# Block 2's matmuls in whole fp32 instead of three products of split operands

## What was changed

The weights of block 2 up to `mix_out` move from the list of split halves to that of whole ones, so they go through `w_whole`, and their products are single fp32 matmuls. The normed input and the retention's output are turned into `h_whole` in fp32, two of four pairs by ACT and two by DVE. The recurrence's gates read the convolved input where DVE wrote it (`h_rows`), the recurrence's output is written to `y_whole` by the multiplication that makes it, and `mix_out` reads the merged features in `rows`. The upper and lower parts of these sources are no longer made. The feed-forward part stays split; its first two halves are split ahead of its norm, as block 2's first two were.

```diff
@@ -74,11 +74,12 @@
 
 
 
+
 WHOLE = (both(["kv0", "b_q", "b_k", "m_qg0", "b_v"] + L0_FILL) + out_halves(0)
-         + both(["kv1", "d_q", "dkv1", "dkv2", "cmp_w1", "m_qg1"] + L1_FILL) + out_halves(1))
-HALVES = (both(["x_lru0", "x_lru1", "r_q", "r_k", "y_lru0", "y_lru1", "lru_w", "r_v0", "r_v1", "g_ret0", "g_ret1"]
-                 + MIX_ORDER + ["mix_out0", "mix_out1"])
-          + both([f"{n}{i}" for i in range(FFN_STEPS) for n in ("up_g", "up_v")][0:2])
+         + both(["kv1", "d_q", "dkv1", "dkv2", "cmp_w1", "m_qg1"] + L1_FILL) + out_halves(1)
+         + both(["x_lru0", "x_lru1", "r_q", "r_k", "y_lru0", "y_lru1", "lru_w", "r_v0", "r_v1", "g_ret0", "g_ret1"]
+                + MIX_ORDER + ["mix_out0", "mix_out1"]))
+HALVES = (both([f"{n}{i}" for i in range(FFN_STEPS) for n in ("up_g", "up_v")][0:2])
           + [h for i in range(1, FFN_STEPS) for h in both([f"up_g{i}", f"up_v{i}", f"down{i - 1}"])]
           + both([f"down{FFN_STEPS - 1}"]))
 
@@ -299,6 +300,9 @@
 
             return rows[:, f // 4, c0 + S * (f % 4):c0 + S * (f % 4 + 1)]
 
+        def tile_of_rows(base, f):
+            return base[:, f // 4, S * (f % 4):S * (f % 4 + 1)]
+
         def pair_of(c0, i):
             return rows[:, i // 2, c0 + 512 * (i % 2):c0 + 512 * (i % 2 + 1)]
 
@@ -311,12 +315,10 @@
         whole_landed = [sem(f"whole_landed{i}") for i in range(WHOLE_SLOTS)]
         w_hi_ready = sem("w_hi_ready")
         w_lo_ready = sem("w_lo_ready")
-        SRC = ([f"x2_{j}" for j in range(4)] + ["xc", "lru_y"] + [f"ret_y{j}" for j in range(4)]
-               + [f"mix{i}" for i in range(4)]
-               + [f"x3_{j}" for j in range(4)] + [f"ffn{j}" for j in range(2 * FFN_STEPS)])
+        SRC = ([f"x3_{j}" for j in range(4)] + [f"ffn{j}" for j in range(2 * FFN_STEPS)])
         src_full = Milestones(sem("src_full"), ["cmp", "xc", "lru_y"] + [f"mix{i}" for i in range(4)]
                               + [f"ffn{j}" for j in range(2 * FFN_STEPS)])
-        src_lo = Milestones(sem("src_lo"), src_full.names[1:])
+        src_lo = Milestones(sem("src_lo"), [f"ffn{j}" for j in range(2 * FFN_STEPS)])
         src_hi = Milestones(sem("src_hi"), SRC)
         proj = Ring([sem(f"proj_full{i}") for i in range(2)], [sem(f"proj_free{i}") for i in range(2)], proj_names())
         xpose = Ring([sem(f"xpose_full{i}") for i in range(2)], [sem(f"xpose_free{i}") for i in range(2)],
@@ -465,7 +467,7 @@
                 for t in range(T):
                     for k in range(KT):
                         mm = products(psum[:, PROJ_BANK + proj.slot((name, half)), t * HC:t * HC + cols],
-                                      pick(src, slice(None), k, slice(t * P, (t + 1) * P)),
+                                      src(k, t) if callable(src) else pick(src, slice(None), k, slice(t * P, (t + 1) * P)),
                                       pick(w, slice(None), k, slice(0, cols)), k == 0, k == KT - 1)
                         if t == T - 1 and k == KT - 1:
                             fill(proj, mm, (name, half))
@@ -765,17 +767,17 @@
                     for _ in features_piece(name, half, src):
                         pass
 
-            project_features("x_lru0", h_t)
-            project_features("x_lru1", h_t)
-            project("r_q", h_t)
-            project("r_k", h_t)
-            project_features("y_lru0", h_t)
-            project_features("y_lru1", h_t)
+            project_features("x_lru0", h_whole)
+            project_features("x_lru1", h_whole)
+            project("r_q", h_whole)
+            project("r_k", h_whole)
+            project_features("y_lru0", h_whole)
+            project_features("y_lru1", h_whole)
             for c, name in enumerate(("rq", "rk")):
                 normed.wait(pe, name)
                 for j in range(2):
                     turn_pair(f"{name}{j}", lambda a, t: rows[:, t, c * 512 + (2 * j + a) * P:c * 512 + (2 * j + a + 1) * P])
-            src_lo.wait(pe, "xc")
+            src_full.wait(pe, "xc")
             begin(("lru_w", 0))
             begin(("lru_w", 1))
             lru_w = [[part.rearrange("p (b k) j -> p b k j", b=4) for part in half_view(("lru_w", c))] for c in range(2)]
@@ -788,12 +790,11 @@
                         for k in range(2):
                             mm = products(bank[:, j * S:(j + 1) * S],
                                           pick(lru_w[c], slice(None), b, k, slice(j * P, (j + 1) * P)),
-                                          pick(y_t, slice(None), 2 * b + k, slice(None)), k == 0, k == 1)
+                                          [tile_of_rows(h_rows, 2 * b + k)], k == 0, k == 1)
                     fill(proj, mm, use)
-                    proj.after[use] -= 1
                     ends(("lru_w", c), *full_value(proj, use))
-            project("r_v0", h_t)
-            project("r_v1", h_t)
+            project("r_v0", h_whole)
+            project("r_v1", h_whole)
             turned(pe, "rq0", "rq1", "rk0", "rk1")
             chunk_read(pe, "r_v0")
             chunk_read(pe, "r_v1")
@@ -824,22 +825,23 @@
                 retention_values(h)
                 if h == 1:
 
-                    project("g_ret0", h_t)
-            project("g_ret1", h_t)
+                    project("g_ret0", h_whole)
+            project("g_ret1", h_whole)
             for name in MIX_ORDER[0:4]:
-                project_features(name, h_t)
+                project_features(name, h_whole)
             normed.wait(pe, "g_ret")
             for j in range(4):
                 turn_pair(f"ret_y{j}", lambda a, t: h_rows[:, t, (2 * j + a) * P:(2 * j + a + 1) * P])
-            src_lo.wait(pe, "lru_y")
-            project_features("lru_o0", y_t)
-            project_features("lru_o1", y_t)
+            src_full.wait(pe, "lru_y")
+            project_features("lru_o0", y_whole)
+            project_features("lru_o1", y_whole)
             turned(pe, "ret_y2", "ret_y3")
-            project_features("ret_o0", h_t)
-            project_features("ret_o1", h_t)
-            src_lo.wait(pe, "mix3")
-            project("mix_out0", y_t)
-            project("mix_out1", y_t)
+            project_features("ret_o0", h_whole)
+            project_features("ret_o1", h_whole)
+            src_full.wait(pe, "mix3")
+            mixed = lambda k, t: [tile_of(1024, k)[:, t * P:(t + 1) * P]]
+            project("mix_out0", mixed)
+            project("mix_out1", mixed)
 
             normed.wait(pe, "x3")
             for j in range(4):
@@ -1101,11 +1103,10 @@
             act.dma_start(late, late_d).then_inc(loaded["late"], 16)
             source("ya1_0", y_whole[0][:, 0:2, :], 0.25)
 
-            split_to(LEAD)
             x_ready.wait(act, "x2")
             square_sums("x2", x)
             act.wait_ge(loaded["late"], 16)
-            sources_hi("x2_", h_t, L("norm1"))
+            even_sources("x2_", h_whole[0], L("norm1"))
 
             def copy_features(name, c0, i0, func=ACT.Copy):
                 for half in range(2):
@@ -1121,7 +1122,6 @@
             copy_features("x_lru1", 3072, 2)
             copy_chunk("r_q", rows[:, :, 0:512])
             copy_chunk("r_k", rows[:, :, 512:1024])
-            upper("xc", y_t[0][:, :, :], h_rows[:, :, :].rearrange("p t (k s) -> p (t k) s", s=S))
             copy_features("y_lru0", 2048, 0, ACT.Gelu_apprx_tanh)
             copy_features("y_lru1", 2048, 2, ACT.Gelu_apprx_tanh)
             act.wait_ge(lru_coef, 1)
@@ -1152,9 +1152,7 @@
             act.wait_ge(lru_ratio, 1)
             nc.scalar.activation(rows[:, :, 3072:4096], rows[:, :, 3072:4096], ACT.Sqrt, scale=0.25).then_inc(lru_root, 1)
             act.wait_ge(lru_root, 1)
-            upper("lru_y", y_t[0][:, :, :], h_rows[:, :, :].rearrange("p t (k s) -> p (t k) s", s=S))
-
-            src_lo.wait(act, "lru_y")
+            src_full.wait(act, "lru_y")
             for h in range(RET_HEADS):
                 arrive(xpose, ("ret", h))
                 for t in range(T):
@@ -1184,13 +1182,9 @@
                             tile_of((1024, 2048)[c], f), bank_of(use)[:, a * S:(a + 1) * S], ACT.Tanh,
                             scale=0.5, bias=half_bias[:, (2 + c) * KT + f:(2 + c) * KT + f + 1])
                     proj.freed(ins, use, act)
-            for j in range(4):
-                source_hi(f"ret_y{j}", h_t[0][:, 2 * j:2 * j + 2, :], L("ret_gn")[:, 2 * j:2 * j + 2])
-            for i in range(4):
-                split_to(proj.after[(f"ret_o{i // 2}", i % 2)] + LEAD)
-                upper(f"mix{i}", y_t[0][:, 2 * i:2 * i + 2, :].rearrange("p k s -> p (k s)"), pair_of(1024, i))
-
-            split_to(proj.after[("mix_out1", 1)] + LEAD)
+            even_sources("ret_y", h_whole[0], L("ret_gn"))
+
+            split_to(LEAD)
             x_ready.wait(act, "x3")
             square_sums("x3", x)
             sources_hi("x3_", h_t, L("norm2"))
@@ -1650,9 +1644,8 @@
             x_ready.mark(V.memset(lam_tmp[:, 7:8], 0.0), "x2", vec)
 
             vec.wait_ge(loaded["late"], 16)
```

(15 more changed lines are left out.)

## The program it belongs to

```python
def second_block(x, positions, norm1_w, w_in, ...):
    h = rms_norm_2(x, norm1_w[l])
    proj = h @ w_in[l]
    q, k, v, g_ret, x_lru, y_lru, gate_ret, gate_lru = jnp.split(proj, SPLIT_POINTS, axis=-1)
    o = chunkwise_retention(rotary(q), rotary(k) * RET_DK ** -0.5, v)
    o = head_group_norm(o, ret_gn_w[l])
    y_a = (o * silu(g_ret)) @ w_ret_o[l]
    xc = causal_depthwise_conv(x_lru, lru_conv_w[l], lru_conv_b[l])
    hl = rg_lru(xc, lru_w_r[l], lru_b_r[l], lru_w_i[l], lru_b_i[l], lru_lambda[l])
    y_b = (hl * gelu(y_lru)) @ w_lru_o[l]
    mix = (sigmoid(gate_ret + merge_gate_b[l, 0]) * y_a
           + sigmoid(gate_lru + merge_gate_b[l, 1]) * y_b)
    x = x + mix @ w_out[l]
    h = rms_norm_2(x, norm2_w[l])
    gate, val = jnp.split(h @ ffn_w_up[l], [D_FF], axis=-1)
    gate = causal_depthwise_conv(gate, ffn_conv_w[l], ffn_conv_b[l])
    x = x + (gelu(gate) * val) @ ffn_w_down[l]
```

## Where the time went without the edit

| what | value |
|---|---|
| median of 3 runs | 1115.82 us (1115.7 to 1116.74) |
| profiled execution | 1115.16 us, span 1113.4 us |
| PE busy | 967.5 us (87% of the span) |
| POOL busy | 538.5 us (48%), of it `w_lo` (L1870) 460.7 us in 624 instructions |
| DVE busy | 463.8 us (42%) |
| ACT busy | 362.0 us (33%), of it `w_hi` (L908) 158.7 us in 156 instructions |
| chain that ended last | PE 21%, POOL 19%, DVE 5%, ACT 4% |
| mark that block 2's input `x` is ready (L1650) | 549.0 us from the span's start |
| mark that the feed-forward part's input is ready (L1803) | 875.9 us |

### Its profile

One profiled execution on the slowest core, in us unless ns is written; L12 is line 12 of the kernel. 1 busy time (PEld: TensorE's weight loads), 2 busy tenths in 40 slices (PEclk: granted clock), 3 DMA queues, 4 the chain that ended last, 5 costly groups with the idle time before them and its releaser, 6 DMA issues.

```text
span 1113.4 us, 15392 instructions
## 1 busy us (share of the span) xinstructions
PE 967.5 (87%) x5960; PEld 870.1 (78%) x5960; DVE 463.8 (42%) x965; ACT 362.0 (33%) x641; POOL 538.5 (48%) x710
## 2 busy tenths in 40 slices
PE   4999799999996987878789887769998699999995
PEld 3888688788884875667689877669998699899994
DVE  1453645511425478875189330550113236222231
ACT  2202333202001421222144474524433434344441
POOL 0030000100100049200469949379889578999993
PEclk9999899999997997787889898979999799999998
DMA  8343122234351221131224434135454345555551
GB/s 324 122 144 116 73 76 81 85 138 145 120 189 39 76 77 38 39 129 74 75 94 138 156 107 154 60 108 189 152 171 152 113 133 170 172 186 176 187 178 49
DMA packets 37608, 139.36 MB, mean 125 GB/s; under 512 B 4256, under 2 KB 4256, under 8 KB 37280
## 3 DMA queue, kind: packets, MB, share of 16 engines
q1 hardware_dynamic: 37392, 136.97, 36.3%
q10 hardware_dynamic: 144, 1.41, 0.4%
HBM read 137.32 MB, written 1.05 MB: 124 GB/s over the span
## 4 chain that ended last, share of the span: by engine, by line
PE 21%; POOL 19%; DVE 5%; ACT 4%; issue 1%; DVEq 0%; ACTq 0%; POOLq 0%
POOL w_lo L1870 19%; PE psum L453 7%; PE psum L454 7%; PE psum L455 7%; DVE y_lo L1274 1%; ACT w_hi L908 1%; DVE h_lo L1248 0%; PE psum L504 0%; DVE h_rows L1749 0%; ACT act_tmp L964 0%; POOL rstd L1902 0%; ACT h_hi L931 0%; ACT y_hi L959 0%; ACT rows L1146 0%; ACT rows L1144 0%
## 5 line engine op out<-in xcount | busy, mean ns | idle before, releaser
L1870 POOL TENSOR_TENSOR w_lo<-raw,w_hi 128x256 fp32r<-128x256 f32 x624 | 460.7, 780 | 107.5 <-ACT w_hi L908 65.9
L452 PE MATMUL psum<-w_whole,h_whole 128*128 128x256 f32 (+1 forms) x960 | 228.2, 396 | 2.2 <-ACT h_whole L943 2.2
L1902 POOL TENSOR_TENSOR rstd<-mean_sq,minus_half 128x2 f32<-128x2 f32 (+4 forms) x20 | 34.1, 1706 | 393.3 <-DVE mean_sq L1286 393.3
L453 PE MATMUL psum<-h_hi,w_hi 128*128 128x256 f32 x704 | 204.9, 291 | 20.1 <-POOL w_lo L1870 16.0
L452 PEld LDWEIGHTS psum<-w_whole,h_whole 128*128 128x128 f32 x960 | 185.7, 200 | 39.1 <-issue 11.2
L454 PE MATMUL psum<-h_lo,w_hi 128*128 128x256 f32 x704 | 204.0, 290 | 0.0
L455 PE MATMUL psum<-h_hi,w_lo 128*128 128x256 f32 x704 | 203.8, 290 | 0.0
L908 ACT ACTIVATE w_hi<-raw 128x1024 fp32r<-128x1024 f32 x156 | 158.7, 1053 | 109.4 <-DMA raw<-in_blocks 64.8
L453 PEld LDWEIGHTS psum<-h_hi,w_hi 128*128 128x128 f32 x704 | 140.3, 199 | 22.5 <-issue 17.6
L455 PEld LDWEIGHTS psum<-h_hi,w_lo 128*128 128x128 f32 x704 | 140.1, 199 | 0.0
L454 PEld LDWEIGHTS psum<-h_lo,w_hi 128*128 128x128 f32 x704 | 140.0, 199 | 0.0
(11 more groups left out here) (264 smaller groups left out, 1402.7 us busy)
## 6 DMA issues: line engine op xcount, KB each, us to landing
raw<-in_blocks SPq DMA_DIRECT2D x156, 512.0 KB, 3.5
w_whole<-in_blocks SPq DMA_DIRECT2D x96, 512.0 KB, 4.4
early<-in_early SPq DMA_DIRECT2D x1, 1647.0 KB, 8.4
attention<-in_late ACTq DMA_DIRECT2D x1, 1380.0 KB, 5.9
rows<-in_mem SPq DMA_DIRECT2D x1, 1024.0 KB, 4.9
x<-in_x SPq DMA_DIRECT2D x1, 1024.0 KB, 10.5
out_x<-h_rows SPq DMA_DIRECT2D x1, 1024.0 KB, 4.0
positions<-in_positions SPq DMA_DIRECT2D x1, 1.0 KB, 10.3
```

What stands on the lines that cost most here:

```text
L452: return nc.tensor.matmul(out, lhs[0], rhs[0], start=start, stop=stop, skip_group_check=shared_bank)
L453: nc.tensor.matmul(out, lhs[0], rhs[0], start=start, stop=False, skip_group_check=shared_bank)
L1870: ins = nc.gpsimd.tensor_tensor(lo[:, at], full[:, at], hi[:, at].bitcast(F32), ALU.subtract)
L1902: rstd_ready.mark(nc.gpsimd.tensor_tensor(rstd[:, n % 2, 0:width], mean_sq[:, n % 2, 0:width], minus_half[:, 0:width], ALU.pow), name, pool)
```

## Measured

The edit hardly moved the run time (+0.32%).

| kernel | median, us | runs | range, us |
|---|---|---|---|
| before | 1116.8 | 20 | 1113.08 to 1120.31 |
| after | 1120.3 | 20 | 1115.54 to 1123.98 |

The ratio is 1.0032, with a 95% interval of 1.0024 to 1.004: the change makes the kernel 3.5 us slower. The profiled execution of the kernel after took 1119.54 us, with a span of 1117.6 us.

What follows compares the result with a forecast made beforehand. The prediction took PE and the splitting of weights to share the limit where the change acts; 49 us of slower products less 44 us regained made 5 us later, so 1121 us, with a range of 1112 to 1131 us.

Steps and rivals of the forecast that it cites:

- A whole half costs 1.16 us more than a split one, 42 of them 49 us.: On PE in block 2: a whole half takes 6.91 us, a split one 5.75 us, so 42 halves add 49 us.
- The cost of a matmul was taken from the spacing of results, not from the mean durations of records on the profile's page.: On PE running without a stop: one fp32 matmul costs 432 ns a product, three fp32r ones 359 ns.
- the sign: Whole kernel: slower by over 0.2% had a chance of 0.6, within 0.2% 0.2, faster by over 0.2% 0.2.
- POOL's 19.3 us of waits vanish, with the low clock behind them.: On PE in block 2: its 19.3 us of waits for POOL go, with the lower clock each wait left behind.
- The block's start gets 4 us shorter.: Start of block 2: some 4 us shorter, as ACT and DVE make sources side by side and POOL answers the norm at once.
- The path from recurrence to retention gets 5 to 7 us shorter, and the last gate projection ends 6 us earlier.: Block 2: without ACT's copies and upper and lower parts, the path shortens some 5 to 7 us; last gate projection about 6 us earlier.
- The twelve halves behind lose 14 us, less 3 for the sources.: Output projections and mix, after the last gate projection: twelve halves without waits lose 14 us, less some 3 us for the sources.
- 44 us forecast: Block 2: time regained from waits that go and shorter paths, with the lower clock behind each wait, counted as 44 us.

## Looking back

### Why the prediction was right

The main cause of the 3.5 us: one fp32 matmul costs PE more than the three fp32r matmuls that it replaces. A half of 16 products takes 6.91 us whole and 5.76 us split. With the change kept but for this pace, block 2 was 43.2 us shorter (287.1 us against 330.3). Most of that loss is given back, because the splitting (of each operand into a rounded upper part and a rest) also held PE up: with POOL's subtraction cut to a quarter for 39 of the 42 halves in the kernel before, block 2 was 26.9 us shorter (300.0 us against 326.9). The step from there to the kernel at the split pace without any splitting (287.1 us, each product issued as three fp32r matmuls on a constant table) is another 300.0 - 287.1 = 12.9 us: the splitting of the sources, ACT's roundings and the quarter of the subtractions that was left, which the runs did not tell apart (PE's idle time is 9.7 us of it). The three add up to the result, 43.2 - 26.9 - 12.9 = +3.4 us, as they must, since each block is compared with the next; what the runs show is the size of each step.

Point by point:

- *A whole half costs 1.16 us more than a split one, 42 of them 49 us.* Right. The spacing after the change is 6.91 us wherever PE runs on in block 2, and 5.76 us at the split pace, so 42 x 1.15 = 48.3 us. Of these, 43.2 us reach the end of the block. Of the gap, 3.8 us are idle time of PE: at the faster pace it waited longer for the retention's gate and the recurrence's gates (6.5 and 4.0 us, against 3.7 and 2.9 us after the change). The other 1.2 us are busy time, at a granted clock of 0.96 against 0.98.
- *The cost of a matmul was taken from the spacing of results, not from the mean durations of records on the profile's page.* That saved the sign. The fp32r records last 290 ns each, three of them 870 ns; the fp32 records 400 ns, two of them 800 ns. By these sums the whole product would be the cheaper one. The records overlap their neighbours (16 x 800 ns would be 12.8 us); the spacing of the evacuations, the reads of finished results out of PSUM (5.76 and 6.91 us for 16 products, 360 and 432 ns each), says the opposite, and the measured times followed it. By the Trainium skill's page "FP8 and Floating Point Precision", section "TensorE Precision Notes", a true fp32 product takes four passes through the array. The trace agrees in kind: 432 ns for one fp32 matmul against 120 ns for one fp32r matmul is 3.6 times.
- *POOL's 19.3 us of waits vanish, with the low clock behind them.* Right; the waits fell to zero after, and cutting POOL's subtractions to a quarter in the kernel before gave 26.9 us. The granted clock rose from 0.91 to 0.95 in that kernel.
- *The block's start gets 4 us shorter.* Close: from the input's mark to the first evacuation it is 19.8 us against 22.1 us before, though the half inside it takes 1.15 us more, so 3.4 us.
- *The path from recurrence to retention gets 5 to 7 us shorter, and the last gate projection ends 6 us earlier.* From the input's mark to ACT's first copy of a retention head it is 158.2 us against 164.4, 6.2 us less, as forecast. But at the first retention gate only 3.7 us of it are left (170.0 us against 173.7), and the last gate projection ends 3.8 us earlier. PE's program has the two halves of the retention's first gate ahead of heads 2 and 3, and whole they take longer: ACT waited 5.88 us for PE there.
- *The twelve halves behind lose 14 us, less 3 for the sources.* They lose 7.2 us. The sources save at two places, not one: 3.0 us at the retention's output and 3.6 us where the merged features go to `mix_out`, now read where DVE wrote them. The second was left out of the forecast.

So the mechanism was right: slower products against waits that go. On the forecast's own footing, with all 42 halves at 1.15 us, 48.3 - 3.4 = 44.9 us were regained, against 44 us forecast: 31.2 us of PE's idle time, and some 13.6 us of busy time (it grew by 34.7 us, not by 48.3). The higher granted clock, 0.98 against 0.91, fits the second part, but no run isolates it, and the forecast gave the clock no price of its own, so its 44 us can't be checked term by term. That the sum came within 2 us is in part luck: followed step by step through the block, the forecast had the last gate projection end 2.2 us too early and the loss behind it 3.8 us too large, and the two errors went opposite ways.

### What to carry to other kernels

Take the cost of a matmul from the spacing of results in a stretch where PE doesn't stop, not from the mean duration of its records, above all when the number of records per product changes. Fewer, wider-typed matmuls can be slower on PE than more narrow ones, and still come out nearly even, if the preparation that they need on other engines was itself holding PE. Before replacing such a scheme, price its two halves apart: here the pace was worth 43 us, the preparation 40 us by difference, and keeping the split products while lightening POOL was worth 26.5 us in the kernel whose subtractions were left out, which says where the time lies, not that those subtractions may be dropped.

### What the runs showed of the hardware

DVE's operations with all inputs in SBUF (the memory that the engines work in) ran slower while POOL subtracted. The convolution of the recurrence is the clearest: twelve instructions of 128x255 took 10.53 us before (878 ns each) while POOL was busy without a break, and 5.07 us after (422 ns each) while POOL was idle. With POOL's subtractions cut to a quarter, and nothing else changed, they took 6.40 us. The four TENSOR_SCALARs ahead of them, with one tensor input, went the same way: 2.68 us before, 1.38 us after. Where one of two inputs lay in PSUM, the time was the same: the SCALAR_TENSOR_TENSORs of 128x512 on the output projections took 0.69 us before, with POOL busy, and 0.69 us after; an addition of two SBUF tiles behind one of them took 0.98 us before and 0.69 us after.

The timeline of DVE before:

```profile
580.28 10.53 DVE L1699 SCALAR_TENSOR_TENSOR h_rows<-rows,attention,h_rows 128x255 f32<-128x255 f32 x12
```

and after:

```profile
579.00 5.07 DVE L1689 SCALAR_TENSOR_TENSOR h_rows<-rows,attention,h_rows 128x255 f32<-128x255 f32 x12
```

The Trainium skill's page "SBUF — State Buffer", section "Who interferes with whom", says that a DVE instruction with two inputs in SBUF contends with a GpSimd instruction that reads SBUF. The trace agrees, and POOL paid as well. Two windows of its timeline in the kernel before show this, the first beside the convolution, the second with DVE all but idle:

```profile
572.84 67.31 POOL L1870 TENSOR_TENSOR w_lo<-raw,w_hi 128x256 fp32r<-128x256 f32 x79 [0.88 <-ACT w_hi L908]
...
737.12 59.42 POOL L1870 TENSOR_TENSOR w_lo<-raw,w_hi 128x256 fp32r<-128x256 f32 x80
```

That is 852 ns each against 743 ns. A half then costs POOL 8 x 852 ns = 6.8 us, against 5.9 us undisturbed; PE needs 5.76 us, so POOL falls behind PE by itself, and faster while DVE works. After the change the convolution was not on the path: it ended at 597.9 us, and ACT evacuated the first product made from it at 650.3 us.
